# A down product's contraction in two halves on the upper and lower rows of TensorE

**Trace summary.** How to read it: one execution, slowest core, us unless ns; L and a number is a source line. 1 busy time by engine, 2 the same in 40 slices (tenths; PEclk the granted TensorE clock), 3 DMA queues, 4 the chain that set the end, 5 groups by cost and what they waited for, 6 DMA issues and landing times.

```text
span 990.5 us, 13030 instructions
## 1 busy us (share of the span) xinstructions
PE 946.7 (96%) x4630; PEld 788.7 (80%) x4630; DVE 554.9 (56%) x697; ACT 483.2 (49%) x713; POOL 156.2 (16%) x204
## 2 busy tenths in 40 slices
PE   5989989999999999999999999999797999999998
PEld 4768778888888887878888888888676888888887
DVE  3746565754545565453755454558887364454543
ACT  4857564634344366663643434447335454434341
POOL 2242630100000047301100000008424000000000
PEclk9999999999999999999999999999798999999999
DMA  8825223755555444221755555465322145655551
GB/s 287 291 91 170 86 85 125 250 178 186 195 172 199 138 171 169 86 86 60 263 198 180 181 199 172 141 201 192 108 85 66 41 155 189 200 178 189 192 169 43
DMA packets 95435, 157.77 MB, mean 159 GB/s; under 512 B 5928, under 2 KB 37624, under 8 KB 95392
## 3 DMA queue, kind: packets, MB, share of 16 engines
q1 hardware_dynamic: 93872, 155.09, 47.1%
q10 hardware_dynamic: 1488, 2.10, 0.7%
q0 software_dynamic: 32, 0.02, 0.0%
HBM read 156.12 MB, written 1.06 MB: 159 GB/s over the span
## 4 chain that ended last, share of the span: by engine, by line
PE 83%; POOL 6%; ACT 4%; DVE 3%; issue 2%; DMA 1%; SPq 0%; ACTq 0%; POOLq 0%; DVEq 0%
PE proj L1404 14%; PE proj L1406 13%; PE proj L1405 13%; PE outp L1406 5%; PE outp L1404 5%; PE outp L1405 5%; PE score L1404 5%; PE score L1406 5%; PE score L1405 5%; PE turn L1431 4%; PE score L1560 2%; PE outp L1605 2%; POOL rope_tmp L1117 1%; ACT whi L1196 1%; POOL zq L1122 1%
## 5 line engine op out<-in xcount | busy, mean ns | idle before, releaser
L1676 DVE TENSOR_TENSOR wlo<-raw,whi 128x2048 fp32r<-128x2048 f32 x145 | 334.9, 2315 | 231.6 <-ACT whi L1202 147.9
L1404 PE MATMUL proj<-whi,set_hi 128*128 128x512 f32 (+1 forms) x656 | 263.3, 401 | 8.6 <-DVE wlo L1676 7.2
L1406 PE MATMUL proj<-whi,set_lo 128*128 128x512 f32 (+1 forms) x656 | 257.4, 392 | 0.0
L1405 PE MATMUL proj<-wlo,set_hi 128*128 128x512 f32 (+1 forms) x656 | 257.0, 392 | 0.0
L1202 ACT ACTIVATE whi<-raw 128x2048 fp32r<-128x2048 f32 x64 | 122.6, 1916 | 143.7 <-PE outp L1406 57.5
L1196 ACT ACTIVATE whi<-raw 128x2048 fp32r<-128x2048 f32 (+1 forms) x81 | 153.0, 1902 | 36.1 <-PE outp L1406 17.6
L1404 PEld LDWEIGHTS proj<-whi,set_hi 128*128 128x128 f32 x656 | 125.3, 191 | 33.9 <-issue 7.6
L1406 PEld LDWEIGHTS proj<-whi,set_lo 128*128 128x128 f32 x656 | 125.0, 191 | 26.6
L1405 PEld LDWEIGHTS proj<-wlo,set_hi 128*128 128x128 f32 x656 | 125.3, 191 | 24.0
L1404 PE MATMUL outp<-whi,set_hi 128*128 128x512 f32 x268 | 105.6, 394 | 0.1
L1091 POOL TENSOR_SCALAR newton<-stat 128x2 f32<-128x2 f32 (+1 forms) x18 | 12.9, 716 | 586.2 <-ACT wT L1267 498.4
(11 more groups left out here) (179 smaller groups left out, 997.8 us busy)
## 6 DMA issues: line engine op xcount, KB each, us to landing
raw<-in_a_w_up SPq DMA_DIRECT2D x32, 512.0 KB, 4.4
raw<-in_a_w_down SPq DMA_DIRECT2D x32, 512.0 KB, 4.5
raw<-in_b_w_up SPq DMA_DIRECT2D x32, 512.0 KB, 4.3
raw<-in_b_w_down SPq DMA_DIRECT2D x32, 512.0 KB, 4.5
raw<-in_w_gate SPq DMA_DIRECT2D x22, 512.0 KB, 3.9
raw<-in_w_up SPq DMA_DIRECT2D x22, 512.0 KB, 4.9
raw<-in_w_down SPq DMA_DIRECT2D x22, 512.0 KB, 3.9
raw<-in_a_w_in SPq DMA_DIRECT2D x20, 512.0 KB, 5.7
```

The source lines that it names most:

```text
L1404: pe.matmul(out_, hi, wh, start=start, stop=False)
L1405: pe.matmul(out_, hi, wl, start=False, stop=False)
L1406: return pe.matmul(out_, lo, wh, start=False, stop=stop)
L1676: dve.tensor_tensor(shaped(wlo, u), shaped(raw, u), shaped(whi, u), ALU.subtract).then_inc(lo_done, 1)
```

**Timings so far.**

- time, median of 3 runs (lowest, highest): 992.09 us (991.79, 992.59)
- profiled execution, span: 990.5 us
- TensorE matmuls, busy: 946.7 us (96%), 4630 instructions
- TensorE weight loads, busy: 788.7 us (80%)
- VectorE, ScalarE, GpSimd, busy: 554.9, 483.2, 156.2 us
- chain that ended last, TensorE's share: 83%

**Computes.**

```python
h2 = rmsnorm(x, norm2_w[l])
x = x + (jax.nn.silu(h2 @ w_gate[l]) * (h2 @ w_up[l])) @ w_down[l]
```

**Patch.** In chunks 0 to 8 (all but the last two, where `between` is given or the last product stands alone) the down product goes through a new function. It cuts each contraction of 128 into rows 0 to 63 and rows 64 to 127. A matmul on the lower-numbered rows into one bank alternates with one on the other rows into the bank two further on, six of each per bank, so the two never write the same bank at once. A new semaphore and `mul_done` keep a bank's second half behind its first.

```diff
+        halves_done = sem("halves_done")
...
+            HALVES = [slice(0, DH), slice(DH, P)]
+
+            def ffn_down_halves(st, j, u, u0, first):
+                wh, wl = shaped(whi, u), shaped(wlo, u)
+                slots = [(b, c, t) for c, b in enumerate("SO") for t in range(NT)]
+                if first:
+                    for b, c, t in slots:
+                        wait(st.freed[b][t])
+
+                def half(rows, slot, m):
+                    b, c, t = slots[slot % 4]
+                    k, part = m // 3, m % 3
+                    cs = slice(c * COLS, (c + 1) * COLS)
+                    x_part = (set_hi, set_hi, set_lo)[part][st.uset][HALVES[rows], k, tok(t)]
+                    w_part = (wh, wl, wh)[part][HALVES[rows], k, cs]
+                    opens = first and m == 0 and (slot < 2 if rows == 0 else slot < 4)
+                    return pe.matmul(banks[b][t][:], x_part, w_part, start=opens, stop=False)
+
+                for slot in range(4):
+                    if slot == 2:
+                        pe.wait_ge(halves_done, j * 2 + 1)
+                    if slot == 3:
+                        pe.wait_ge(mul_done, j * 6 + (2 * u0 + 1))
+                    for m in range(6):
+                        half(0, slot, m)
+                        ins = half(1, slot + 2, m)
+                    ins.then_inc(mul_done if slot % 2 else halves_done, 1)
...
-                ffn_down(st, u0 + 2, 0, first, False, between)
+                if between:
+                    ffn_down(st, u0 + 2, 0, first, False, between)
+                else:
+                    ffn_down_halves(st, j, u0 + 2, u0 + 2 - 3 * peel, first)
```

**Predicted.** It took TensorE to bound the kernel in the gated FFN. 992.1 + 1.6 (weight loads) + 1.8 (entering and leaving the split form) gave about 995.5 us, 8 in 10 between 988.8 and 1020.

**Effect.** The edit hardly moved the run time (+0.45%).

The changed kernel takes 997.34 us, median of 4 runs (996.32 to 998.02), beside 992.34 us for the kernel before on the same chip. The ratio is 1.0045, with a 95% interval of 1.0033 to 1.0057: slower by 3.3 to 5.7 us; the medians are 5.0 us apart. Its profiled execution spans 995.9 us, 5.4 us more than the one of before.

A forecast was written before the change was run, and what follows sets the result against it.

The forecast's parts named there:

- TensorE bounds this stage: In the gated FFN, the 50 us from 900 on: TensorE busy without a break, VectorE 24 us, ScalarE 21 us.
- Two halves overlap on the two halves of the array: In the split down products: streams overlap fully, each half keeps its gap, 0.227 us for a pair, nothing gained.
- The way to be faster: Between products: the gap vanishes when halves alternate, 216 x 0.014 = 3.0 us less, 989.1 us; faster overall given 0.24.
- the rival of no overlap: Slow side, split down products: halves do not overlap at all, +49 us, 1041 us; no chance of its own given.
- A pair needs two f32 weight loads: In each pair of halves: two loads make 0.22 to 0.236 us, up to +1.9 us for 216; +1.6 us taken.
- Entering and leaving the split form: At both ends of each split down product, 9 times each: array may drain, 0.1 us each time, +1.8 us.
- The waits added: In the split down products: they wait on work that ended about 1.4 us earlier and should cost nothing.

**Why the prediction was right in its direction and low in its size.**

It said slower by 3.4 us, to 995.5 us; measured was slower by 5.0 us (3.3 to 5.7), to 997.3 us. The forecast lies just inside that interval; that it was low shows in the trace, where the nine chunks alone grew by 4.4 us. **The main cause is the change between whole products (128 rows) and split ones (pairs of 64-row halves), 18 times, at nearly 0.25 us each: 4.4 us in the trace.** With a third of the pairs and as many changes of form the kernel was still 5.2 us slower, and with two thirds of the pairs and twice the changes 8.9 us.

- *TensorE bounds this stage and everything in it lies on the path.* Right: it is busy without a break before and after, at a granted clock of 1.00, and each chunk grew from 16.81 to 17.30 us with all of it in the time.
- *Two halves overlap on the two halves of the array, but each keeps its own gap, so a pair costs what a whole product cost and nothing is gained.* Right: the halves of a pair start within 0.01 us of each other, and once a run of pairs has settled they follow at 0.227 us, as whole products did. The way to be faster, the gap of 0.014 us vanishing, did not occur; neither did the rival of no overlap, 1041 us.
- *A pair needs two f32 weight loads of 0.11 to 0.118 us, one behind the other, so it costs up to 0.236 us; +1.6 us.* Wrong, and the 1.6 us was a pick from a range of 0 to 1.9 us. The rate of one load was read rightly: behind a restart a load follows the one before at 0.11 us. (The Trainium skill, page TensorE: Matmul & The Clock Gate, section LDWEIGHTS, gives columns / 1.2 in ns, from which 107 ns is an estimate for 128 columns; the trace agrees, with 0.11 us.) But the loads for the two halves of the array start together (842.98 and 842.98 us), so a pair pays for one. Behind the second pair of each chunk nine spacings are 0.232 us on average, 0.4 us too much in all, and that belongs to the entry; the other 117 spacings between pairs are 0.227 us on average.
- *Entering and leaving the split form may drain the array, 0.1 us each time; +1.8 us.* This is the term that was mis-sized: right as a mechanism and less than half of the size. At an edge the next load starts 0.1 us after the last product's stream has ended, which is the size that was estimated; but then the load itself, 0.11 us, is in the open, which the estimate left out. That makes 0.20 us at each edge, 3.6 us. Some nine spacings behind each edge are also about 0.005 us longer than 0.227, which adds 0.8 us, half of it in the pairs behind entries and half in the whole products behind exits: 4.4 us in all. With the down products left whole and twelve pairs in each gate-and-up product put right behind transposes, where the load is in the open anyway, the entry still cost 0.20 us. (The Trainium skill, page TensorEngine Tiling (Array Packing), section Key Properties, says that changing the tiling mode drains TensorE, while going from tile to tile in one mode does not; the traces agree, with 0.20 us for a change and none between the halves.)
- *The waits added cost nothing.* Right: no spacing inside a split down product stands out. Where the pairs sat on two banks only, and a wait asked for work just issued, it cost 0.34 us.

The two errors had opposite signs, 1.6 us too much for the loads (1.6 against nothing) and 2.6 us too little for the edges (1.8 against 4.4). That the sum was nearer than its terms is luck.

Open is why spacings stay at about 0.232 us for some nine products after a change of form. They do so behind transposes in the kernel before as well, at about 0.231 us.

**What to carry to other kernels.**

Cutting a contraction that already fills 128 rows into two halves of 64 bought nothing with products of 512 columns: each half streams all columns and keeps its own gap between products, 0.227 us from one to the next either way. Count the changes between whole and split products, not the halves; each was 0.2 to 0.25 us on a busy TensorE, in both places tried. If contractions of 64 must be used beside whole ones, collect them into one run: with 16 pairs in two runs a chunk lost 0.97 us, with 24 in one run 0.49 us.

**What the runs showed of the hardware.**

- At a change between 128-row and 64-row products the next weight load starts 0.07 us before the recorded end of the last product, at every one of the edges in five kernels, also behind transposes. The second product behind the change comes 0.20 us late, and some nine more spacings are about 0.005 us long.
- Weight loads for the two halves of the rows run side by side: the load records of a pair start at the same time and take 0.18 us each, so a pair needs no more time than one whole load (0.19 us).
- Each half of the rows has its own order. With six halves on one side issued ahead of six on the other, the first of the later six started 0.58 us after the first of the earlier ones and ahead of three of them, and the chunk grew by only 0.63 us over perfect alternation. The Trainium skill (page TensorE: Matmul & The Clock Gate, section The mechanism) has matmuls start and end in the order of the program; in this trace the starts hold to that within one half of the rows and not across the two, and the measurement decides.
- Writing each product to another bank than the one before, with all rows in use, cost nothing: 16.81 us a chunk either way.
